# Three reorderings inside the mixers of a two-block transformer kernel

**Profiler page.** One profiled execution on the slowest core, in us unless ns is written; L12 is line 12 of the kernel. 1 busy time (PEld: TensorE's weight loads), 2 busy tenths in 40 slices (PEclk: granted clock), 3 DMA queues, 4 the chain that ended last, 5 costly groups with the idle time before them and its releaser, 6 DMA issues.

```text
span 2526.0 us, 30661 instructions
## 1 busy us (share of the span) xinstructions
PE 2382.1 (94%) x12338; PEld 1940.8 (77%) x12338; DVE 1392.1 (55%) x2101; ACT 1167.2 (46%) x1928; POOL 33.7 (1%) x50
## 2 busy tenths in 40 slices
PE   7999998999999999989999899999899999988998
PEld 6888566778878885667788788786688788756886
DVE  5653864366565538643565665434565566434655
ACT  5453433355555435443554554314554454444553
POOL 0001000000000010000000000000000000000000
PEclk9999999999999999999999999979999999989999
DMA  7672322266656624223566466331466566404563
GB/s 225 182 228 92 134 101 100 100 182 186 199 153 198 210 96 153 84 86 132 156 186 198 147 189 196 116 123 67 125 200 194 156 194 184 159 34 125 178 197 109
DMA packets 446117, 383.59 MB, mean 152 GB/s; under 512 B 12557, under 2 KB 376090, under 8 KB 445850
## 3 DMA queue, kind: packets, MB, share of 16 engines
q1 hardware_dynamic: 445706, 380.58, 48.6%
q10 hardware_dynamic: 272, 1.05, 0.1%
HBM read 380.54 MB, written 1.05 MB: 151 GB/s over the span
## 4 chain that ended last, share of the span: by engine, by line
PE 51%; DVE 4%; ACT 2%; issue 0%; POOL 0%; DMA 0%; ACTq 0%; SPq 0%
PE psum L445 16%; PE psum L468 11%; PE psum L450 8%; PE psum L709 3%; PE psum L717 3%; PE psum L571 2%; PE psum L678 1%; PE psum L1284 1%; PE psum L631 1%; PE psum L700 1%; DVE arena_r L407 1%; DVE hat L282 1%; DVE ring_r L556 1%; PE psum L298 0%; PE psum L1415 0%
## 5 line engine op out<-in xcount | busy, mean ns | idle before, releaser
L445 PE MATMUL psum<-arena_r 128*128 128x512 f32 x2816 | 710.2, 394 | 4.4 <-ACT arena_r L402 4.4
L445 PEld LDWEIGHTS psum<-arena_r 128*128 128x128 f32 x2816 | 522.3, 190 | 107.5 <-DVE arena_r L313 6.6
L468 PE MATMUL psum<-arena_r 128*128 128x512 f32 x2112 | 513.0, 392 | 6.5 <-DVE arena_r L517 6.5
L468 PEld LDWEIGHTS psum<-arena_r 128*128 128x128 f32 x2112 | 385.2, 188 | 82.5 <-issue 9.7
L407 DVE TENSOR_TENSOR arena_r<-gu_w,arena_r 128x1024 fp32r<-128x1024 f32 x352 | 429.1, 1221 | 7.6 <-ACT arena_r L402 7.6
L450 PEld LDWEIGHTS psum<-arena_r 128*128 128x128 f32 x2816 | 385.0, 191 | 27.5
L485 ACT ACTIVATE arena<-psum 128x512 f32<-128x512 f32 x176 | 105.1, 597 | 626.9 <-PE psum L450 626.9
L510 DVE TENSOR_TENSOR arena<-psum,arena 128x512 f32<-128x512 f32 x176 | 121.6, 691 | 494.2 <-ACT arena L485 493.9
L450 PE MATMUL psum<-arena_r 128*128 128x256 f32 x2816 | 393.4, 283 | 0.0
L402 ACT ACTIVATE arena_r<-gu_w 128x1024 fp32r<-128x1024 f32 x352 | 368.6, 1050 | 0.0
L418 DVE TENSOR_TENSOR arena_r<-dn_w,arena_r 128x1024 fp32r<-128x1024 f32 x176 | 214.4, 1218 | 3.5 <-ACT arena_r L413 3.5
(11 more groups left out here) (278 smaller groups left out, 2114.7 us busy)
## 6 DMA issues: line engine op xcount, KB each, us to landing
gu_w<-in_ffn_w_gate SPq DMA_DIRECT2D x176, 512.0 KB, 4.0
gu_w<-in_ffn_w_up SPq DMA_DIRECT2D x176, 512.0 KB, 5.4
dn_w<-in_ffn_w_down SPq DMA_DIRECT2D x176, 512.0 KB, 5.9
ring<-in_w_in SPq DMA_DIRECT2D x14, 2048.0 KB, 8.3
ring<-in_ev_w_in SPq DMA_DIRECT2D x5, 2048.0 KB, 7.9
ring<-in_cross_wk SPq DMA_DIRECT2D x4, 2048.0 KB, 9.5
ring<-in_cross_wv SPq DMA_DIRECT2D x4, 2048.0 KB, 7.9
ring<-in_w_out SPq DMA_DIRECT2D x4, 2048.0 KB, 9.0
```

The source lines that it names most:

```text
L445: PE.matmul(psum[:, g, :], gu_hi_t[:, s, j, k * P:(k + 1) * P], flat(hT_parts[:, k, :, :]), start=(k == 0), stop=False, skip_group_check=True)
L468: t = PE.matmul(psum[:, ACC[2 * i + half], :], l[:, s, i * P:(i + 1) * P], r[:, s, half * 512:(half + 1) * 512], start=(b == 0 and p == 0) ...
```

**Old kernel.**

| | us |
|---|---|
| median of 3 runs | 2526.05 (2522.79 to 2529.78) |
| profiled execution | 2527.29 |
| its span | 2526.0 |
| TensorE busy | 2382.1 (94%) |
| VectorE busy | 1392.1 (55%) |
| ScalarE busy | 1167.2 (46%) |
| mean granted TensorE clock | 0.97 |

**Computes.**

```python
def hybrid_mixer(h, w_in, lb, out_norm_w, fox_bf, w_out):
    hq, hf, hi, hg, fq, fk, fv, ff = jnp.split(h @ w_in, offsets, axis=-1)
    ...
    o_h = hgrn2_chunk_scan(q_h, k_h, v_h, logf_h)
    logf_f = jax.nn.log_sigmoid(ff + fox_bf)          # the forget gate
    o_f = forgetting_attention(fq, fk, fv, logf_f)    # uses its running sum
    return concat(o_h, o_f) @ w_out

def _even_mixer(h, ...):
    q_a, kc, vc, ks, vs, kw, vw, gates, q_b, k_b, v_b = split(h @ w_in)
    # _nsa: kc and vc are cut into 15 blocks of 32 tokens and each block
    # (2048 values) goes through two small products, w1 (2048x128) and w2
    kc = silu(blocks(kc + pos_k) @ ck_w1) @ ck_w2
    vc = silu(blocks(vc + pos_v) @ cv_w1) @ cv_w2
    ...

def _mla_mixer(h, ...):
    ...                                               # 16 heads, in 8 pairs
    return out.reshape(b, s, H * MLA_V) @ w_out
```

**Patch.** The compression weights for keys and values become one ring load of 2 MB. The products of each set are put between the products of qa 2 and of qa 3, two to each of theirs. The forget gate keeps its first operation in step 5; the rest is moved behind the last step's product with q. In MLA, the first two splits of the out-projection move from steps -1 and 0 to steps 1 and 2. Since the ring has one load less, the later loads change slots.

```diff
-    LOADS += [("even", w) for w in ("kv", "w", "qa", "ck", "cv", "qb", "kb", "vb", "wo0", "wo1")]
+    LOADS += [("even", w) for w in ("kv", "w", "qa", "c", "qb", "kb", "vb", "wo0", "wo1")]
...
-    def dve_fox_gate(DVE, l):
+    def dve_fox_logit(DVE, l):
         DVE.wait_ge(*product[l, "fg", 0])
         DVE.tensor_scalar(fz, psum[0:HEADS_F, product_at[l, "fg", 0], 0:S], fox_bias[:, l:l + 1], None, ALU.add).then_inc(*fox_z.tick(l))
+
+    def dve_fox_gate(DVE, l):
         DVE.wait_ge(*fox_z[l])
...
                 if ("fg", 0) in jobs_at[step]:
+                    dve_fox_logit(DVE, l)
+                if step == len(SPREAD) - 1:
                     dve_fox_gate(DVE, l)
...
+    cmp_w = weights(("even", "c"), 32, P)
...
-        sp_load(SP, ("even", "ck"), compress("nsa_cmp_k_w1_2"), product["even", "gates", 1])
-        sp_load(SP, ("even", "cv"), compress("nsa_cmp_v_w1_2"), product["even", "qa", 3])
-        sp_load(SP, ("even", "qb"), w_in[:, :, 1304:1816], even_pe["ck"])
+        SP.wait_ge(*product["even", "gates", 1])
+        for j, name in enumerate(("k", "v")):
+            SP.dma_start(cmp_w[:, 16 * j:16 * (j + 1), :], compress(f"nsa_cmp_{name}_w1_2")).then_inc(*ring_in[slot_of["even", "c"]].tick(("even", "c", j)))
+        sp_load(SP, ("even", "qb"), w_in[:, :, 1304:1816], product["even", "qa", 3])
...
+    def pe_even_qa_compress(PE, j, m):
+
+        key, name = ("even", "qa", j), ("ck", "cv")[m]
+        b = product_at[key] = bank(PE, rot_raw[key])
+        c = misc_at[name] = bank(PE, even_hid[m])
+        PE.wait_ge(*ring_in[slot_of["even", "c"]]["even", "c", 1])
+        PE.wait_ge(*cut[m])
+        w = weights(("even", "qa"), KT, 512)
+        for k in range(KT):
+            t = PE.matmul(psum[:, b, 0:S], w[:, k, j * P:(j + 1) * P], hT[:, k, :], start=(k == 0), stop=(k == KT - 1))
+            for kk in (2 * k, 2 * k + 1):
+                u = PE.matmul(psum[:, c, 0:2 * NCMP], cmp_w[:, 16 * m + kk, :], flat(blocks[:, m, kk, :, :]), start=(kk == 0), stop=(kk == 15))
+        t.then_inc(*product.tick(key))
+        u.then_inc(*even_pe.tick(name))
...
-        for j in range(4):
-            pe_even_rotated(PE, "qa", j, ("qa", 512), j * P, ("even", "kw", 0) if j == 0 else ("even", "qa", j - 1))
+        for j in range(2):
+            pe_even_rotated(PE, "qa", j, ("qa", 512), j * P, ("even", "kw", 0) if j == 0 else ("even", "qa", 0))
+        for j in (2, 3):
+            pe_even_qa_compress(PE, j, j - 2)
+            pe_rotate(PE, ("even", "qa", j - 1), P, tmp_of["qa", j - 1], ev_swap)
         pe_rotate(PE, ("even", "qa", 3), P, tmp_of["qa", 3], ev_swap)
...
-        for j in range(4):
+        for j in range(2):
             act_even_raw(ACT, "qa", j)
         for j, name in enumerate(("ck", "cv")):
+            act_even_raw(ACT, "qa", j + 2)
             ACT.wait_ge(*even_pe[name])
...
-            if step in (-1, 0, ML_PAIRS):
-                act_out_hi(ACT, "mla", OUT_PARTS, (-1, 0, ML_PAIRS).index(step))
+            if step in (1, 2, ML_PAIRS):
+                act_out_hi(ACT, "mla", OUT_PARTS, (1, 2, ML_PAIRS).index(step))
...
-            if step in (-1, 0, ML_PAIRS):
-                dve_out_lo(DVE, "mla", OUT_PARTS, (-1, 0, ML_PAIRS).index(step))
+            if step in (1, 2, ML_PAIRS):
+                dve_out_lo(DVE, "mla", OUT_PARTS, (1, 2, ML_PAIRS).index(step))
```

More of the change, by code:

```diff
@@ L1509, in pe_even @@
             pe_project_N(PE, ("even", "gates", i), wg, 2 * P, 24, i, hT, even_gate[i], n)
-        for j in range(4):
-            pe_even_rotated(PE, "qa", j, ("qa", 512), j * P, ("even", "kw", 0) if j == 0 else ("even", "qa", j - 1))
-        pe_rotate(PE, ("even", "qa", 3), P, tmp_of["qa", 3], ev_swap)
[L1513 to L1520, removed]
+        for j in range(2):
[3 more added lines that the diff above has]
+            pe_rotate(PE, ("even", "qa", j - 1), P, tmp_of["qa", j - 1], ev_swap)
+        pe_rotate(PE, ("even", "qa", 3), P, tmp_of["qa", 3], ev_swap)
         PE.wait_ge(*even_hid[1])
```

**After the run.** New time over old: 0.9928, so faster.

The kernel with the change took 2505.1 us (median of 8 runs, 2500.69 to 2521.47) against 2524.95 us before in the same job (8 runs, 2522.74 to 2529.78). The ratio is 0.9928 with a 95% interval of 0.9906 to 0.9950. A second job gave 2508.19 us (6 runs) against 2524.14 us, ratio 0.9943 (0.9922 to 0.9963). So by the medians 16 to 20 us were gained where 17.5 us were forecast.

The account below looks back on a forecast made before the run. TensorE, busy 94% of the span, was taken to set the pace, so only its idle and following half-clock stretches count. Gate 9, compression 4.5 and MLA 4 us sum to 17.5 us, so 2508.5 us, range 2498 to 2520 us.

Parts of the forecast that it names:

- the forget gate's chain: Layer 1's HGRN steps: moved behind the last product with q, TensorE's gap closes; 3 to 6 us a layer, 9 for two.
- the new wait in the last step: HGRN's last step: VectorE becomes the limit once the gate's chain has moved, so 3 to 6 us a layer were counted.
- The assumption that layer 0 has the same gap: HGRN layer 0: the gap seen in layer 1 was assumed there too, giving 9 us for the two layers.
- The compression products: Even mixer: placed between qa's, the second set avoids a 1.51 us load wait and its slower 7.03 us; gain 4 to 5 us.
- The hiding of weight loads: Compression products: short products partly hide their weight loads behind 256-column ones, within the 4 to 5 us gain.
- The new wait for the cut blocks: Compression products: a new wait of 1 us for the cut blocks, within the net gain of 4 to 5 us.
- the load comes earlier: Compression weights: one transfer of 2 MB, issued some 10 us before qa 2.
- the way in which the time could come out longer: qa 2's load wait and MLA steps 1 and 2 stalling into half clock, 10 us each: 2531 us; slower 0.04.
- MLA: MLA's first split, moved two steps on, frees maximum and exponential from a 4.90 us idle; steps 1, 2 give part back; net 4 us.

**Why the prediction was right.**

**The main cause.** The gain comes above all from moving the forget gate's chain on VectorE (3.2 us of small operations) out of the path of the product that TensorE's column sums wait for, in both HGRN layers. Between two fixed operations on either side of the last two steps the time was 22.3 to 23.9 us with the gate in step 5 and 17.4 us with it behind the last product, in every trace of both kinds; that is 5.8 us a layer and 11.7 us in all. With everything but the gate changed the kernel took 2518.12 us, with the gate too 2508.19 us, and 2524.14 us before. Over all four pairs of kernels that differ only in the gate the timed gain is 8.6 us on average (5.2 to 10.8), against 4.6 us for MLA's part and 2.3 us for the compression part.

**Some 40% of it is not idle time.** The forecast said that TensorE idles 3.4 us and then runs some 12 us at a mean granted clock of 0.57. Both went. A kernel that left the gate where it was and only gave TensorE products to run through the gap measured the two apart: at that place 2.4 us a layer were the half clock that followed the gap, 3.45 us the gap. The forecast counted 3 to 6 us a layer and 9 us for both. At the place itself 5.8 us a layer was measured, 11.7 us for both, since the new wait in the last step, 1.62 us, was less than the 2.4 to 5.4 us that the forecast took off its 3.4 us of gap and 5 us of half clock. In timed runs 8.6 us arrived, which is close to the 9 us; that the rest did not arrive is not explained, and the forecast did not foresee it. The assumption that layer 0 has the same gap held (3.42 us).

**The compression products** were to give 4 to 5 us. The even mixer became 3.8 us shorter (193.7 to 189.9 us) in the profiled runs: the wait for the second load went (1.51 us), and the second set no longer ran at half clock (7.03 us against 3.78 for the first). The hiding of weight loads, named as a part of the gain, is small: a group of two records of qa and four of compression takes 0.87 us, and the same apart, at full clock, 2 x 0.226 + 4 x 0.118 = 0.92 us; over 16 groups less than 1 us. The new wait for the cut blocks was forecast at 1 us and measured at 0.75. As a timed change, though, the part is small: alone it took 2523.48 us against 2523.52 (ratio 0.9994, 0.9981 to 1.0007), and over the four pairs of kernels that differ only in it it gave 2.3 us on average (0.8 to 5.1), half of what was forecast. The step that failed was "the load comes earlier", taken as safe: the forecast gave it some 10 us, measured from an execution in which the first of the four qa projections ran at half clock (6.42 us). In an execution in which that projection ran at full clock (3.70 us) the products waited 2.58 us for the load and then ran at half clock for 41 us, and the even mixer took 202.2 us. Without the compression part and with that projection at full clock it took 190.4 and 191.7 us. So the part is worth 3.8 us in one kind of execution and cost over 10 us in the one trace of the other kind. That such executions keep the average down is likely, but the timed runs have no traces that would show it. The forecast had named this wait for the load as one half of the way in which the time could come out longer, at 10 us.

**MLA** was to give 4 us net, and gave 4.4 us in the profiled run (124.7 to 120.3 us). A wait of 4.90 us, held up by the first split on VectorE ahead of the first maximum, fell to 0.74 us, and steps 1 and 2 gave back a new wait of 2.15 us. In the five traces with the splits moved MLA took 117.8 to 122.6 us, in the five without 124.7 to 129.4 us. Alone the part was worth 2.4 us by the medians (ratio 0.9985, 0.9974 to 0.9997), and 4.6 us on average over the four pairs of kernels that differ only in it. This term came out as forecast.

**The sum** of 17.5 us (2508.5 us forecast) was measured as 19.85 us (2505.1 us) and, in a second job, 15.95 us (2508.19 us). That the parts could be added was assumed. The parts alone sum to 11.6 us by their ratios and the whole to 14.4 to 18.2, with intervals of some 5 us either way on the whole; whether the parts help each other isn't settled. Averaged over the four pairs each, the parts are worth 8.6, 2.3 and 4.6 us where 9, 4.5 and 4 us were forecast. So the ways in which the gate and MLA gain were read rightly. That the sum came so close has some luck in it: the compression term came out half as large as forecast, and the two measurements of the same kernel lie some 2 us above and below the forecast gain.

**What the clock is worth.** Over 31 runs of the kernel before, the mean granted clock of a run went from 0.966 to 0.973 and its span from 2530.8 to 2518.0 us, so 0.001 of mean clock goes with some 1.8 us. The mean over the runs was 0.9704 for the kernel before; with the change it was 0.9764 in the first measurement and 0.9755 in the second job (0.9702 before, there), which by that figure is 9.5 to 11 us, an estimate. This is no cause beside the others: the half clock that went with the gaps is part of it. At the same clock of 0.973 a run of before spans 2518.0 us, and runs with the change 2511.0 and 2514.8 us. The Trainium skill (TensorE: Matmul & The Clock Gate, Part 1: The HAM clock gate) states that the clock is either at half or at full rate, that it follows how busy the array has just been, and that the number of slow products differs between executions of one kernel. The traces agree in that only 0.5 and 1.0 are granted, and the first block's cross-attention in layer 1, which no edit touches, took 88.2 us from norm to norm with no half clock in two traces and 92.2 us with 10 us of it in the one before. As to what the array had just been doing they agree in part: half clock came behind the gaps of 3.4 us, but it also came with no gap ahead of it (below). No run here tells how the clock is decided.

**What to carry to other kernels.**

A short chain of small operations on a helper engine costs what it delays. Look for the place where the slow engine's next large operation does not stand behind it, and count, beside the idle time, the half clock that the traces show after such gaps, less the wait that comes up once the products run fast again. Do not take a load as hidden because one trace shows no wait: compare when it lands with the fastest that the work in front of it can run, not with the speed that this work had in the profile. Where the half clock differs from one execution to the next, judge an edit of a few microseconds by the stage it acts on in several traces, with and without it, and its worth by many timed runs of several pairs of kernels that differ only in it.

**What the runs showed that was not expected.**

Filling a gap of 3.4 us with useless products ahead of the column sums, in both HGRN layers, cost nothing at the place and took away the half clock behind it (20.87 us in place of 23.25 on average), and the kernel as a whole still did not become faster (2528.53 us against 2523.52, ratio 1.0013, 0.9999 to 1.0026): its runs had the same mean clock as before. So a local gain in clock need not arrive in the total, and what takes it away was not found.

Behind a wait of 2.58 us for the compression load the clock stayed at half for 41 us. For the first half of this TensorE was busy all the time (20.00 us busy in 20.00), with products of 256 and of 30 columns in turn, and then for 18.86 us in 20. A busy engine by itself did not bring the clock back in that stretch.

Nor did a busy engine always keep it. In the traces of the kernels before and after, the clock fell at the end of a stretch of 128-column products, just ahead of the first qa projection, and in the 20 us up to there TensorE's records have no idle gap. The window of the trace after that ends there, where the clock fell at 1635.6 us:

```profile
1616.00:1636.00 20.00, 20.00 (x138) 18.57 (x137) 6.21 (x20) 3.74 (x9) 0.00 (x0) 0.99 0.30 106
```

In the traces with the gate alone, with gate and MLA, and in the second one of the whole change the same products in the same order lost no clock there. In these traces this difference, which no edit makes, decided whether the products had to wait for the compression load.
